# Identity products ahead of the first real ones, and a new order of the first loads and tiles, in a decoder layer on eight cores

**Trace summary.** How to read it: one execution, slowest core, us unless ns; L and a number is a source line. 1 busy time by engine, 2 the same in 40 slices (tenths; PEclk the granted TensorE clock), 3 DMA queues, 4 the chain that set the end, 5 groups by cost and what they waited for, 6 DMA issues and landing times.

```text
span 647.6 us, 6305 instructions; the slowest of 8 cores (644.4 to 647.6 us)
## 1 busy us (share of the span) xinstructions
PE 538.7 (83%) x2660; PEld 265.4 (41%) x2660; DVE 171.6 (26%) x290; ACT 169.3 (26%) x249; POOL 2.6 (0%) x13
## 2 busy tenths in 40 slices
PE   3999999999999999999999986656666676666665
PEld 3867666545685788633333321111111111111111
DVE  3896788533534622022100000000000000000002
ACT  4773987646426534211000000000000000000001
POOL 1000000000000000000000000000000000000000
PEclk9999999999999999999999999999999999999999
DMA  8999986799999999999999999999999999999992
GB/s 247 340 334 342 339 284 194 232 288 331 344 340 344 342 328 335 320 336 343 335 340 343 339 341 337 338 340 346 335 343 334 343 343 342 334 343 341 333 338 103
DMA packets 29725, 208.12 MB, mean 321 GB/s; under 512 B 3696, under 2 KB 3712, under 8 KB 4864
## 3 DMA queue, kind: packets, MB, share of 16 engines
q1 hardware_dynamic: 29120, 207.12, 94.7%
q10 hardware_dynamic: 576, 0.59, 0.3%
HBM read 207.17 MB, written 0.52 MB: 321 GB/s over the span
## 4 chain that ended last, share of the span: by engine, by line
PE 51%; DMA 44%; DVE 2%; ACT 2%; issue 0%; DVEq 0%; SPq 0%; ACTq 0%
DMA ring<-w_down 16%; DMA late<-w_in_ffn 11%; DMA ring<-w_in_ffn 9%; PE z_ps L720 7%; PE z_ps L437 5%; PE z_ps L438 5%; PE z_ps L439 5%; DMA late<-w_down 5%; PE bank L501 4%; PE bank L605 4%; PE bank L437 3%; PE bank L720 3%; PE bank L439 3%; PE bank L438 3%; PE bank L594 3%; PE bank L480 2%
## 5 line engine op out<-in xcount | busy, mean ns | idle before, releaser
L720 PE MATMUL z_ps<-ring,own 128*64 128x512 f32 x400 | 94.6, 602 | 35.5 <-DMA ring<-w_in_ffn 35.5
L720 PEld LDWEIGHTS z_ps<-ring,own 128*64 128x64 f32 x400 | 25.9, 137 | 100.1 <-DMA ring<-w_in_ffn 57.3
L720 PE MATMUL z_ps<-late,own 128*64 128x512 f32 x200 | 47.4, 601 | 13.7 <-DMA late<-w_in_ffn 13.7
L437 PE MATMUL z_ps<-act,wx_hi 128*128 128x512 f32 x96 | 40.1, 417 | 9.9 <-DVE act L1075 9.9
L1043 ACT ACTIVATE silu_sb<-z_ps 128x256 f32<-128x256 f32 x6 | 2.3, 384 | 174.5 <-PE z_ps L508 174.5
L605 PE MATMUL bank<-ring,h_sb 128*64 128x512 f32 x128 | 30.7, 602 | 16.6 <-DMA ring<-w_down 16.6
L605 PE MATMUL bank<-late,h_sb 128*64 128x512 f32 x136 | 32.3, 601 | 13.0 <-DMA late<-w_down 12.1
L1043 ACT ACTIVATE silu_sb<-bank 128x256 f32<-128x256 f32 x5 | 1.9, 384 | 153.4 <-PE bank L508 153.4
L438 PE MATMUL z_ps<-act,wx_hi 128*128 128x512 f32 x96 | 38.1, 397 | 0.0
L439 PE MATMUL z_ps<-act,wx_lo 128*128 128x512 f32 x96 | 38.1, 397 | 0.0
L1416 DVE TENSOR_SCALAR q_sb<-z_ps,stat 128x512 f32<-128x512 f32 x10 | 7.5, 750 | 96.1 <-PE z_ps L720 96.1
(11 more groups left out here) (220 smaller groups left out, 791.4 us busy)
## 6 DMA issues: line engine op xcount, KB each, us to landing
ring<-w_in_ffn SPq DMA_DIRECT2D x56, 1024.0 KB, 32.8
late<-w_in_ffn SPq DMA_DIRECT2D x26, 1024.0 KB, 32.9
late<-w_down SPq DMA_DIRECT2D x17, 1024.0 KB, 33.5
ring<-w_down SPq DMA_DIRECT2D x16, 1024.0 KB, 33.5
ring<-w_out_rows SPq DMA_DIRECT2D x11, 1024.0 KB, 11.2
wide<-w_down SPq DMA_DIRECT2D x10, 1024.0 KB, 34.3
ring<-w_q SPq DMA_DIRECT2D x8, 1024.0 KB, 28.4
ring<-w_g SPq DMA_DIRECT2D x8, 1024.0 KB, 16.9
```

Of the source, the lines that this page charges most:

```text
L437: pe.matmul(ps, lh, rh, start=start, stop=False, skip_group_check=shared)
L720: mm = pe.matmul(ps[hp * OWN:(hp + 1) * OWN, :], lhs[:, kt, :], chunk("gu", 8 * i + n)[:, at:at + NC], start=first and kt == 0, stop=last ...
```

**Old kernel.**

| what | value |
|---|---|
| median of 3 runs | 648.93 us (648.25 to 650.47) |
| the profiled execution's own time | 649.36 us |
| its span, slowest core (all cores) | 647.6 us (644.4 to 647.6) |
| TensorE busy | 538.7 us, 83% |
| VectorE, ScalarE busy | 171.6 us, 169.3 us, 26% each |
| read from HBM | 207.17 MB, 321 GB/s over the span |
| chain that ended last | TensorE 51%, DMA 44% |

**Task.**

```python
def reference(x, ...):                       # x: (1, 512, 2048) float32, one layer
    hn = rmsnorm(x, pre_mix_norm)
    proj = hn @ w_in                         # split into q, k, v, x_lru, g_lru, 1024 wide each
    y_attn = stick_breaking_attention(q, k, v)          # 8 heads of 128
    xc = causal_depthwise_conv(x_lru, conv_w, conv_b)
    y_lru = rg_lru(xc, ...) * gelu(g_lru)               # 8 blocks of 128
    y = concat(rmsnorm(y_attn), rmsnorm(y_lru))
    x = x + rmsnorm(y @ w_out) * post_mix_norm
    f = (silu(rmsnorm(x) @ w_gate) * (rmsnorm(x) @ w_up)) @ w_down
    return x + rmsnorm(f) * post_ffn_norm
```

**Modification.** TensorE multiplies the 128 x 128 identity by itself 18 times before its first tile; the result is overwritten. The loads come in this order: w_x's first quarter, the first half of x's first chunk, w_x's second quarter, x's second half, the rest of w_x's first chunk; from the second chunks on, x's is ahead of w_x's. Tiles 0 and 1 are taken in turns for the first quarter, two contraction blocks each, and ScalarE and VectorE split in that order.

```diff
--- before.py
+++ after.py
@@ -28,6 +28,7 @@
 CHUNK = 2048
 PITCH = 2304
 RING = 13
+WARM = 18
 
 
 class Steps:
@@ -75,8 +76,8 @@
             due[kind, n] = start + each * (m + 1)
 
     for n, (split, summed) in enumerate(((15, 24), (27, 33), (43, 39), (48, 42))):
-        use("wx", [n], split, 1)
-        use("xT", [n], summed, 1)
+        for kind, until in (("wx", split), ("xT", summed))[::-1 if n else 1]:
+            use(kind, [n], until, 1)
     use("q", [0, 1], 44, 1.8)
     use("gates", [0], 148.2, 1)
     use("wx", [4], 69.3, 1)
@@ -305,6 +306,8 @@
         h_ready = sem("h_ready")
         last_half = sem("last_half")
         first_quarter = sem("first_quarter")
+        second_quarter = sem("second_quarter")
+        next_quarter = sem("next_quarter")
         first_half = sem("first_half")
         down_half = sem("down_half")
         end_squared = sem("end_squared")
@@ -402,13 +405,18 @@
                 src = source[key[0]][key[1]][:, 0:CHUNK]
                 s = place[key][0]
                 if key == ("wx", 0):
-                    sp.dma_start(slots[s][:, 0:CHUNK // 4], src[:, 0:CHUNK // 4]).then_inc(first_quarter, 16)
                     x_slot, x_src = chunk("xT", 0), xT[0]
-                    for k in range(2):
-                        part = slice(k * CHUNK // 2, (k + 1) * CHUNK // 2)
-                        sp.dma_start(x_slot[:, part], x_src[:, part]).then_inc(first_half if k == 0
-                                                                               else loaded[place["xT", 0][0]], 16)
-                    sp.dma_start(slots[s][:, CHUNK // 4:], src[:, CHUNK // 4:]).then_inc(loaded[s], 16)
+                    fourth, half = CHUNK // 4, CHUNK // 2
+                    sp.dma_start(slots[s][:, 0:fourth], src[:, 0:fourth]).then_inc(first_quarter, 16)
+                    sp.dma_start(x_slot[:, 0:half], x_src[:, 0:half]).then_inc(first_half, 16)
+                    sp.dma_start(slots[s][:, fourth:half], src[:, fourth:half]).then_inc(second_quarter, 16)
+                    sp.dma_start(x_slot[:, half:], x_src[:, half:CHUNK]).then_inc(loaded[place["xT", 0][0]], 16)
+                    sp.dma_start(slots[s][:, half:], src[:, half:]).then_inc(loaded[s], 16)
+                    continue
+                if key == ("wx", 1):
+                    fourth = CHUNK // 4
+                    sp.dma_start(slots[s][:, 0:fourth], src[:, 0:fourth]).then_inc(next_quarter, 16)
+                    sp.dma_start(slots[s][:, fourth:], src[:, fourth:]).then_inc(loaded[s], 16)
                     continue
                 if key == ("xT", 0):
                     continue
@@ -629,8 +637,15 @@
                     mm.then_inc(gains_across, 1)
 
             pe.wait_ge(consts_ready, 1)
-
-            for q in range(3):
+            for _ in range(WARM):
+                pe.matmul(bank[3][:, 0:P], ident[:, :], ident[:, :], start=True, stop=True)
+
+            for kts in ((0, 1), (2, 3)):
+                for n in range(2):
+                    x_tile(n, kts)
+            for n in (2, 3):
+                x_tile(n, range(4))
+            for q in (1, 2):
                 for n in range(4):
                     x_tile(n, range(4 * q, 4 * q + 4))
             pe.wait_ge(own_made, 1)
@@ -812,6 +827,10 @@
 
                 if h == 0:
                     act.wait_ge(first_quarter, 16)
+                elif h == 4:
+                    act.wait_ge(second_quarter, 16)
+                elif h == 1:
+                    act.wait_ge(next_quarter, 16)
                 else:
                     await_chunk(act, "wx", h % 4 if h < 16 else h // 4)
                 m = wx_turn[h]
@@ -819,10 +838,10 @@
                     act.wait_ge(x_quarter, m - 3)
                 copy_high(wx_hi[:, wx_turn[h] % 4, :], wx_quarter(h), wx_high)
 
-            def xT_part(q):
+            def xT_part(q, ks=range(4)):
                 if q:
                     await_chunk(act, "xT", q)
-                for k in range(4):
+                for k in ks:
                     kt = 4 * q + k
                     if kt == 0:
                         act.wait_ge(first_half, 16)
@@ -860,12 +879,15 @@
             act.dma_start(prm[:, :, :], lru_params).then_inc(small_loaded, 16)
             act.dma_start(valid_sb[:, :], valid).then_inc(small_loaded, 16)
             act.wait_ge(gains_loaded, 16)
-            xT_part(0)
-            for n in range(1, 4):
-                wx_part(4 * n)
+            xT_part(0, (0, 1))
+            wx_part(4)
+            xT_part(0, (2, 3))
+            wx_part(8)
+            wx_part(12)
+            xT_part(1, (0, 1))
             wx_part(1)
+            xT_part(1, (2, 3))
             wx_part(5)
-            xT_part(1)
             wx_part(9)
             squares(0)
             wx_part(13)
@@ -1068,8 +1090,8 @@
                 dve.wait_ge(wx_high, wx_turn[h] + 1)
                 rest(wx_lo[:, wx_turn[h] % 4, :], wx_quarter(h), wx_hi[:, wx_turn[h] % 4, :], wx_split)
 
-            def xT_rest(q):
-                for k in range(4):
+            def xT_rest(q, ks=range(4)):
+                for k in ks:
                     kt = 4 * q + k
                     dve.wait_ge(xT_high, kt + 1)
                     nc.vector.scalar_tensor_tensor(out=act_lo[:, kt, :],
@@ -1120,12 +1142,15 @@
 
             wx_rest(0)
             dve.wait_ge(gains_loaded, 16)
-            xT_rest(0)
-            for n in range(1, 4):
-                wx_rest(4 * n)
+            xT_rest(0, (0, 1))
+            wx_rest(4)
+            xT_rest(0, (2, 3))
+            wx_rest(8)
+            wx_rest(12)
+            xT_rest(1, (0, 1))
             wx_rest(1)
+            xT_rest(1, (2, 3))
             wx_rest(5)
-            xT_rest(1)
             wx_rest(9)
 
             def add_squares(q):
```

**Forecast.** TensorE was taken to bound the kernel up to about 130 us, with DMA setting the end. Its 1.9 us lead moves the end whole: 648.9 - 1.9 = 647.0 us, range 645.8 to 649.1.

**Effect.** About level: a run takes 0.42% less time than it did.

The changed kernel took 646.13 us (median), the kernel before 648.4 us in the same comparison. The ratio is 0.9958 (95% interval 0.9946 to 0.9969), so it is faster by 0.42%: 0.0042 x 648.4 = 2.7 us, with 2.0 to 3.5 us by the interval. The medians by themselves are 2.3 us apart and the two profiled executions 4.4 us (spans of 647.6 and 643.2 us), so the size is taken from the ratio.

The account below looks back on a forecast made before the run.

Parts of the forecast that it names:

- the last term of the sum: End of the kernel: DMA's idle shrinks by TensorE's 1.9 us and the end moves whole, 648.9 - 1.9 = 647.0 us.
- The slow pace is worth 1.9 us: First nine products: 3.94 us at the lower speed, 2.05 us at the later pace, so warm TensorE is 1.9 us ahead.
- Identity products delay nothing: Before the first real product: all 18 start near 2.3 us and end by 8.5, or 10.0 at half speed, delaying nothing.
- The clock falls back in the gap: Before the first real product: slow pace returns, nothing saved, x's second half costs up to 0.8 us, giving 649.7 us.
- The new order removes the stall of tile 1: Splitting of tile 1's weights: turns and an earlier quarter remove the stall; under 0.2 us of it expected.
- a wider slack in front of the sums of squares: Squares summed at 46.33 us, needed at 48.18: x's earlier chunks should widen the slack of 1.85 us.
- The lead moves the end whole: From 70 to 130 us: TensorE frees slots 1.9 us earlier, DMA's idle shrinks by that, the end moves equally.

**Why the prediction was wrong in its size and right in its mechanism.**

The forecast was 647.0 us from 648.9, a gain of 1.9 us, with no clear difference (within 0.3%) as the likeliest outcome. The kernel became faster by 0.42%, 2.7 us (2.0 to 3.5), a clear difference. The sign and the main mechanism held. The step that failed is the last term of the sum, that the end moves by the 1.9 us of TensorE's lead and no more: the lead measured 1.97 us and the end moved by 2.7. Where the other 0.7 us come from stays open. A product is one matmul instruction here, and the lead is by how much earlier the first query product starts, near 44 us, in the mean of the eight cores.

**Main cause.** TensorE bounds the kernel up to some 130 us, and DMA, which sets the end, waits for it there. The identity products keep TensorE at work in the 6.6 us before the first real product (2.31 to 8.87 us on the slowest core), so the first nine real ones start some 0.23 us apart in place of 0.43; and the new order of loads, splits and tiles delivers what a TensorE at that pace needs. This gives 1.97 us of lead at 44 us. Neither half is worth much alone: the identity products by themselves gave 0.46 us of lead and 0.3 us of time (-0.3 to 0.8), as TensorE then stood up to 1.69 us for w_x's first chunk. The new order by itself gave 0.08 us of lead; its one time to compare, 647.02 us, lies in the spread of the kernel before (646.86 to 648.65), while the mean span of its cores, on dies at the full clock, was 1.3 us shorter (give or take 0.7), so its own worth is not well known. The better number for it is the kernel with 32 identity products in place of 18, which has the new order and a lead of -0.16 us: 0.3 us (-0.3 to 1.0). Both together, timed twice, gave 2.7 and 2.8 us.

**The slow pace is worth 1.9 us.** Right: on the slowest core nine products took 3.94 us before and take 2.16 us after, and over all cores the 13th product starts 1.89 us earlier (13.98 and 12.09 us). Neither comes from an earlier first product, which starts at 9.20 and 9.16 us.

**Identity products delay nothing.** Wrong on part of the cores. The prediction had them end by 8.5 us, or 10.0 at the slow pace, and set that against one core's first real product at 9.94 us; before, the eight cores began between 8.21 and 9.94 us. After, the identity products ended between 8.26 and 9.52 us. On the slowest core x's first split was ready at 7.99 us and the first real product began at 8.87, right behind them; on core 4 they held it up for 0.94 us. On other cores they ended first, and TensorE waited up to 1.34 us more for x. In the mean of cores they cost 0.28 us, which doesn't show in the first starts (9.20 and 9.16 us) because the split happened to be ready 0.28 us earlier in this execution (8.82 against 9.10 us). That the length matters is shown by 32 of them in place of 18: the first real product came 2.3 us later (11.41 against 9.09 us) and the gain shrank to 0.3 us (-0.3 to 1.0).

**The clock falls back in the gap** was the way to no gain. In the changed kernel it didn't: after gaps of 1.34 and 1.48 us behind the identity products the real ones kept the fast pace. It can: without the turns of tiles one core waited 2.00 us after six products, and from 14.52 to 17.50 us its products were 0.43 us apart again, which cost it 1.5 us. The waits of 0.79 to 1.97 us on the other seven cores did no such thing.

**The new order removes the stall of tile 1**, a TensorE that has outrun the splitting of its weights. Right: behind its first product no core of the changed kernel waited more than 0.25 us in this stage, and without the new order 1.5 of the 1.97 us of lead are gone. Three pieces hang together. The second quarter of w_x comes early enough for tile 1; that pushes x's second half back, so that TensorE would stand 0.79 to 2.00 us after six products, as the kernel with these loads but tile 0 taken whole before tile 1 showed (lead 0.51 us, or 0.85 without the core whose pace fell back); and the turns, two blocks of each tile at a time, fill just this wait. x's second chunk ahead of w_x's was priced only as a wider slack in front of the sums of squares, which was 1.73 us in place of 1.85. It was worth more: with the old order of the later chunks the lead was 1.20 us and the gain 1.7 us (1.0 to 2.5), since splits then came up to 0.68 us too late near 20 us and up to 0.54 us near 37 us.

**The lead moves the end whole.** The mechanism is shown. The first load of w_k was issued at 97.18 us in place of 99.15 in the mean of the cores, and the first of w_in_ffn at 208.48 in place of 210.45: 1.97 us earlier, the lead itself. DMA moved 0.73 and 0.61 MB more between 85 and 130 us in the two profiles of the changed kernel, which is 2.1 and 1.8 us at 340 GB/s. And with 32 identity products, which took 2.1 us of the lead and left all else as changed, 2.4 us of the gain (1.4 to 3.4) were gone. The size is not fully told: 1.97 and 2.00 us of lead came with 2.7 and 2.8 us of time. Both intervals begin at 2.0 us, so the 0.7 us of surplus may be measurement, but it came twice. A surplus of 0.5 to 0.8 us stands in all four timed comparisons of a kernel with the new loads (the other two: 0.3 us of gain with -0.16 of lead, 1.7 with 1.20), and none in the one with the old loads (0.3 with 0.46). So the new loads may give some of it by a way of their own; no run isolates that. From 160 to 630 us DMA moved some 159 MB before and after alike, but the rates are whole GB/s, and half a GB/s over this stretch is 0.24 MB or 0.7 us, so the surplus can't be seen or ruled out there.

**What could mislead in the profile after.** TensorE is busy 566.2 us in place of 538.7, and from 300 to 400 us 100% in place of 93%. That is its clock: 0.81 there on the slowest core, and a mean of 0.95 on die 0. It cost nothing that can be seen: die 1, at 0.998, had a median span of 642.3 us and die 0 642.5, and the second timing of the same kernel, whose profiled execution had no core under 0.99, gave the same gain. TensorE waits for DMA in that part, so a slower TensorE only fills its waits.

**What to carry to other kernels.**

Work for an idle TensorE ahead of its first real product pays only if that product's successors are ready at the full pace: count, product by product, when each operand's split is ready, and move loads and tiles together with it. Where a bounded ring of buffers makes the transfers wait for an engine early on, a microsecond won by that engine in its first products is still there at the end, some 500 us later. Each microsecond that a filler runs on behind the first operand is lost again (2.3 us longer took 2.4 us of gain here), so its end is to be set by the earliest core's first operand.

**What the runs showed of the hardware.**

The granted clock in the windows is 1.00 from 0 to 14 us in the kernel before, though the products there start 0.43 us apart (512 columns, 1.2 GHz) and from 13.88 us on 0.23 (close to 2.4 GHz). The slow pace at the start is read from the starts of the products, not from that column, though the column did fall when the slow pace came back later on (below). The Trainium skill, page "TensorE: Matmul & The Clock Gate", Part 1, has 1.2 GHz as the state of an idle array, which activity lifts to 2.4; the trace agrees with 0.43 and 0.23 us. Most waits between products didn't bring the slow pace back: after 1.69 us with the identity products alone, and after 0.79 to 1.97 us on seven cores of the kernel without turns, the products were 0.23 us apart again from the second on. On its core 4, after a wait of 2.00 us, six products ran fast and the next ones 0.43 us apart from 14.52 to 17.50 us. The windows show that as a clock of 0.58 from 14 to 16 us:

```profile
14.00:16.00 2.00, 2.00 (x7) 1.56 (x6) 0.75 (x2) 0.60 (x1) 0.00 (x0) 0.58 0.98 332
```

The windows' clock shows another fall, to 0.81 on core 2 from 300 to 400 us:

```profile
die 0 (median of its cores): 642.5 us, clock 0.950
die 1 (median of its cores): 642.3 us, clock 0.998
```

These are the two dies of the changed kernel's first profile. The same page, in the same part, tells of a limit of 13/16 of the clock (0.81) for a whole die with three or more cores in dense matmuls; the number agrees. But in another execution of the same kernel only some of a die's cores had a low mean clock: 0.952 and 0.949 on cores 0 and 1 beside 0.994 on cores 2 and 3. The measurement decides, and it needn't be the whole die.

Transfers that were issued at the same moment landed up to 1.7 us apart on different cores: in the kernel before, x's first half, issued at 1.24 us, was first used, by a ScalarE that waited for it, at 6.53 us on core 7 and at 8.26 us on core 1.
